# Eight splits of the gate weights and the order of the last sigmoids and roots, in the tail of a mixture-of-experts layer

**Profile.** One profiled execution on the slowest core, in us unless ns is written; L12 is line 12 of the kernel. 1 busy time (PEld: TensorE's weight loads), 2 busy tenths in 40 slices (PEclk: granted clock), 3 DMA queues, 4 the chain that ended last, 5 costly groups with the idle time before them and its releaser, 6 DMA issues.

```text
span 1114.7 us, 14857 instructions
## 1 busy us (share of the span) xinstructions
PE 1025.4 (92%) x4502; PEld 736.4 (66%) x4503; DVE 819.0 (73%) x1364; ACT 583.1 (52%) x812; POOL 191.8 (17%) x173
## 2 busy tenths in 40 slices
PE   4999687689978999999999999999999999988796
PEld 3787456567536677777777776777777777755384
DVE  6644877673678787887788787878877787854896
ACT  4223875512125566556556655655565566544546
POOL 3111210320011122122212211221221122111000
PEclk8999988699998999999999999999999999989798
DMA  7332020323217899999999988998898899976951
GB/s 215 108 100 76 1 76 0 127 119 132 95 35 315 306 354 374 361 360 367 364 350 369 349 353 347 343 358 331 349 353 328 345 370 371 394 314 258 390 192 76
DMA packets 69521, 290.60 MB, mean 261 GB/s; under 512 B 22384, under 2 KB 22896, under 8 KB 43376
## 3 DMA queue, kind: packets, MB, share of 16 engines
q1 hardware_dynamic: 50192, 255.54, 60.2%
q0 software_dynamic: 19008, 33.60, 8.0%
q10 hardware_dynamic: 288, 1.05, 0.3%
HBM read 286.97 MB, written 38.80 MB: 292 GB/s over the span
## 4 chain that ended last, share of the span: by engine, by line
PE 76%; DVE 15%; ACT 5%; issue 3%; DMA 0%; POOL 0%; DVEq 0%; ACTq 0%
PE PS L1978 21%; PE PS L1956 11%; PE PS L1958 11%; PE PS L1957 11%; PE PS L1943 5%; PE PS L1712 3%; PE PS L1713 3%; PE PS L1714 3%; PE PS L1966 2%; DVE wl L1025 2%; DVE h L1513 1%; DVE h L1512 1%; PE PS L1853 1%; PE PS L2046 1%; PE PS L1918 1%
## 5 line engine op out<-in xcount | busy, mean ns | idle before, releaser
L1330 DVE TENSOR_TENSOR ul<-RU,uh 128x2048 fp32r<-128x2048 f32 x132 | 296.6, 2289 | 48.2 <-ACT uh L853 48.2
L853 ACT ACTIVATE uh<-RU 128x2048 fp32r<-128x2048 f32 x132 | 246.2, 1926 | 5.1 <-issue 5.1
L1978 PE MATMUL PS<-WD,WK 128*128 128x512 f32 x528 | 240.2, 598 | 4.3 <-issue 3.9
L1956 PE MATMUL PS<-ul,xgh 128*128 128x512 f32 x528 | 213.5, 404 | 0.0
L1958 PE MATMUL PS<-uh,xgl 128*128 128x512 f32 x528 | 207.5, 393 | 0.0
L1957 PE MATMUL PS<-uh,xgh 128*128 128x512 f32 x528 | 206.4, 391 | 0.0
L1978 PEld LDWEIGHTS PS<-WD,WK 128*128 128x128 f32 x528 | 100.9, 191 | 106.3 <-issue 100.7
L1643 POOL DMA_INDIRECT routed<-WK,ixd x66 | 68.0, 1030 | 525.2 <-DVE WK L1346 496.1
L841 ACT ACTIVATE xgh<-PS 128x512 fp32r<-128x512 f32 x132 | 71.7, 595 | 96.0 <-PE PS L1943 95.9
L1346 DVE TENSOR_SCALAR WK<-PS,wgt 128x512 f32<-128x512 f32 x66 | 49.6, 751 | 93.4 <-PE PS L1978 93.4
L1958 PEld LDWEIGHTS PS<-uh,xgl 128*128 128x128 f32 x528 | 99.7, 189 | 22.2
(11 more groups left out here) (271 smaller groups left out, 1365.0 us busy)
## 6 DMA issues: line engine op xcount, KB each, us to landing
RU<-in_w_dram SPq DMA_DIRECT2D x132, 1024.0 KB, 7.9
WD<-in_w_dram SPq DMA_DIRECT2D x66, 1024.0 KB, 11.9
TL<-routed SPq DMA_DIRECT2D x16, 1024.0 KB, 7.4
wraw<-in_w_in_dram SPq DMA_DIRECT2D x20, 512.0 KB, 4.7
wraw<-in_w_out_dram SPq DMA_DIRECT2D x8, 512.0 KB, 4.6
TL<-in_w_ple_gate_dram SPq DMA_DIRECT2D x2, 2048.0 KB, 11.1
h<-in_x_dram SPq DMA_DIRECT2D x4, 512.0 KB, 6.9
swu<-in_ws_dram SPq DMA_DIRECT2D x2, 1024.0 KB, 5.9
```

The lines of the kernel that those rows point to most:

```text
L853: act.activation(up_half(uh[w][:, :], g), up_half(RU[:, w, :], g), ACT.Copy).then_inc(up_hi, 1)
L1330: v.tensor_tensor(up_half(ul[w][:, :], g), up_half(RU[:, w, :], g), up_half(uh[w][:, :], g), ALU.subtract).then_inc(up_lo, 1)
L1956: pe.matmul(up_bank(s % 2), xh, up_cols(ul[w][:, :], c), start=(c == 0), stop=False)
L1978: mm = pe.matmul(PS[:, 6 + n, :], hTe[:, s % 2, c, :], wdn[w][:, c, n * BANK:(n + 1) * BANK], start=(c == 0), stop=(c == FC - 1))
```

**Old kernel.**

- time, median of 3 runs: 1111.62 us (1111.08 to 1113.11)
- the profiled execution: 1116.29 us, span 1114.7 us
- mean granted TensorE clock: 0.962
- PE busy: 1025.4 us (92%)
- DVE busy: 819.0 us (73%)
- ACT busy: 583.1 us (52%)
- chain that ended last, whole span: PE 76%, DVE 15%, ACT 5%, issue 3%

**Task.**

```python
def rms_norm(x, g):
    y = x * lax.rsqrt(jnp.mean(x * x, axis=-1, keepdims=True) + EPS)
    return y * g

h = h + moe_ffn(rms_norm(h, ln_moe[l]), ...)      # 64 routed experts, top 8, and a shared one
ple_gate = jax.nn.sigmoid(rms_norm(h, ln_ple[l]) @ w_ple_gate[l])   # (512,1024) @ (1024,1024)
h = h + ple_gate * (p[l] @ w_ple_proj[l])                           # (512,256) @ (256,1024)
return rms_norm(h, ln_f)
```

**Patch.**

- In the last expert step, ScalarE splits chunks 0 to 3 of the gate weights ahead of that step's sigmoid, after the up products of the step before it have been read (`up_full`); VectorE makes their low parts ahead of that step's product.
- After the experts, ScalarE splits chunks 4 and 5, copies the two transposed tiles of `p`, splits chunks 6 and 7, and then copies the projection's 8 results. Before, chunks 4 to 7 stood between those copies. VectorE makes only four low parts here.
- At the end, ScalarE's last norm of tile 0 comes ahead of the sigmoid of unit 5, the root of tile 2 behind the sigmoid of unit 7, and the separate load of the root's table is gone. VectorE's order follows.

```diff
@@ ScalarE
+            def gate_hi_part(c):
+                eng.wait_ge(wpg_in[c // 4], 16)
+                act.activation(gate_hi[c // 4][:, c % 4, :], wpg[c // 4][:, c % 4, :], ACT.Copy, scale=gain_p[:, c:c + 1]).then_inc(wpg_hi, 1)
+
             def turn(e, s, first=False, last=False):
                 if not last:
                     tx(e + 1, (s + 1) % U)
                 if not first:
                     hidden_evac(e - 1, (s - 1) % U)
+                if last:
+                    eng.wait_ge(gain_p_in, 16)
+                    eng.wait_ge(up_full, STEPS - 1)
+                    for c in range(4):
+                        gate_hi_part(c)
...
-            eng.wait_ge(gain_p_in, 16)
-            gate_hi_part(0)
-            gate_hi_part(1)
+            for c in range(4, 6):
+                gate_hi_part(c)
             p_evac_(0)
             p_evac_(1)
-            gate_hi_part(2)
-            gate_hi_part(3)
-            for u in range(4):
-                proj_evac(u)
-                gate_hi_part(4 + u)
-            for u in range(4, NT * HALVES):
+            for c in range(6, KC):
+                gate_hi_part(c)
+            for u in range(NT * HALVES):
                 if u == NT * HALVES - 1:
                     eng.wait_ge(routed_done, 2)
                 proj_evac(u)
...
             sum_norm(3)
+            last_norm(0)
             gate(5)
-            last_norm(0)
             last_norm(1)
             gate(6)
-            last_norm(2)
+            eng.wait_ge(ple_done, HALVES * 3)
+            squares(3, 2)
             gate(7)
-            sqrt_table()
+            root(3, 2)
             last_norm(3)
@@ VectorE
+            def gate_low(c):
+                eng.wait_ge(wpg_hi, c + 1)
+                v.scalar_tensor_tensor(out=gate_lo[c // 4][:, c % 4, :], in0=wpg[c // 4][:, c % 4, :], scalar=gain_p[:, c:c + 1],
+                                       in1=gate_hi[c // 4][:, c % 4, :], op0=ALU.mult, op1=ALU.subtract).then_inc(wpg_lo, 1)
...
+                if left == 1:
+                    for c in range(4):
+                        gate_low(c)
                 act_mul(e, s)
...
-            for c in range(KC):
-                eng.wait_ge(wpg_hi, c + 1)
-                v.scalar_tensor_tensor(...).then_inc(wpg_lo, 1)
+            for c in range(4, KC):
+                gate_low(c)
...
             sum_root(3)
+            mean_square(3, 0)
             ple(4)
-            mean_square(3, 0)
-            ple(5)
             last_norm(0)
             mean_square(3, 1)
-            ple(6)
+            ple(5)
             last_norm(1)
             mean_square(3, 2)
+            ple(6)
+            ple(7)
             last_norm(2)
-            ple(7)
             mean_square(3, 3)
             last_norm(3)
```

More of the change, by code:

```diff
@@ L929, in _ @@
             eng.wait_ge(experts_done_v, 1)
-            def gate_hi_part(c):
-                eng.wait_ge(wpg_in[c // 4], 16)
-                act.activation(gate_hi[c // 4][:, c % 4, :], wpg[c // 4][:, c % 4, :], ACT.Copy, scale=gain_p[:, c:c + 1]).then_inc(wpg_hi, 1)
             def p_evac_(u):
@@ L1502, in _ @@
             eng.wait_ge(experts_done_a, 1)
-            for c in range(KC):
-                eng.wait_ge(wpg_hi, c + 1)
-                v.scalar_tensor_tensor(out=gate_lo[c // 4][:, c % 4, :], in0=wpg[c // 4][:, c % 4, :], scalar=gain_p[:, c:c + 1],
-                                       in1=gate_hi[c // 4][:, c % 4, :], op0=ALU.mult, op1=ALU.subtract).then_inc(wpg_lo, 1)
+            for c in range(4, KC):
+                gate_low(c)
             def choice_pair(t, g):
```

**Effect.** Run time went down by 0.69%.

The changed kernel takes 1103.63 us (median of 6 runs, 1102.05 to 1107.35) against 1112.09 us for the kernel before in the same runs (1111.08 to 1114.68). The ratio is 0.9931 with a 95% interval of 0.9912 to 0.9951: faster by 0.7%, between 5.4 and 9.8 us.

What follows compares the result with a forecast made beforehand. The prediction had VectorE set the pace at the head of the tail, TensorE waiting 6.19 us for the first sum; 7 to 8 us there and net 1.4 at the end sum to 9, giving 1102.6 us, range 1100.0 to 1106.0.

Steps and rivals of the forecast that it cites:

- Nothing lost: Last expert step: four early splits make the product some 1.8 us late, while TensorE is on down matmuls until 1019.2 us.
- the worst case in the prediction: Late weights hold the last step's sigmoid and product 6 us, 4 beyond slack; planes bound the sums: 1115 us; slower: 0.02.
- Now the projection is what TensorE ends last: Head of the tail: tile 0 summed by about 1043, projection ends 1045.1, gate matmuls start 1048.8 instead of 1054.64: 5.8 us.
- From there TensorE is full: From the first gate matmul TensorE has no gaps; a 0.9 us wait for VectorE goes, perhaps 1.4 of lower clock too.
- the forecast of 7 to 8 us for the head: Head of the tail: 5.8 us from earlier gate matmuls, a later wait of 0.9, perhaps 1.4 at the lower clock.
- The end: Kernel's end: unit 7's sigmoid, about 2 us late, follows TensorE at once; tile 2's row product slips in: net 1.4 us.

**Why the prediction was right, and where it was off.**

Times here are counted from the start of VectorE's last copy of an expert's result, called zero, with the length of the tail being that to the start of the last row product: 86.23 us before, 76.29 after, 9.94 less. The medians differ by 8.5 us, the ratio of 0.9931 (0.9912 to 0.9951) means 5.4 to 9.8. The forecast was 9 us less, 1102.6 with a range of 1100.0 to 1106.0; 1103.63 was measured.

**The main cause.** The kernel is faster because VectorE starts to add the experts' results to `h` 8.0 us sooner: 9.22 us instead of 17.23. Ahead of the additions VectorE makes the low parts of the gate weights, and before the change it waited there for the high parts, which ScalarE made between copies that wait for TensorE's projection. With the splits ahead of those copies, and four of them in the last expert step, the low parts end at 7.7 us instead of 17.3. That the place of the splits decides, and not only how many are left in the tail, was shown by two kernels that split four chunks early and differ only in where the other four stand, with a projection of 14.00 us in both. Behind the projection's first four copies the first gate matmul came at 26.49 us, behind its last four at 33.40 (before: 30.73); the latter kernel's time was 1.0019 times that of before (0.9992 to 1.0047), with four splits and four low parts fewer in the tail and with the new end. The Trainium skill, in "PSUM — Partial Sum Buffer", section "Engine vs sequencer instructions", says that the queues of ScalarE and VectorE are strict FIFO; the 12.85 us that VectorE stood idle in that last kernel, with the weights in place and ScalarE at the copies, agree.

**How much of it is the change.** The two profiled executions also differ in the clock of the projection: it took 16.62 us before, with a granted clock of 0.50 in its first 5 us, and 14.00 after, with 1.00. Before the change the projection's length goes straight into the start of the additions: with only the new end added to the kernel before, a projection of 15.70 us brought the first gate matmul at 29.81 us instead of 30.73. After the change it does so only when the projection is long: 22.89 us at 14.00, 23.18 at 15.42 and 23.46 at 15.70 (this one with half of each pair of planes left out). So at 15.70 us on both sides the first gate matmul comes 6.35 us sooner (29.81 to 23.46), and an estimate for 14.00 on both sides, from the same 0.92 us for 0.92, is 5.2 (28.1 to 22.9). So 1.5 to 2.6 of the 7.84 us between the two traces come with the projection's clock. Whether the change has a part in that clock is open: kernels with early splits had projections of 14.00 (three times), 15.42 and 15.70 us, those without 15.70 (twice) and 16.62. With 6.35 in place of 7.84, and 2.1 for the end, the sum is 8.45, where the medians differ by 8.5; with the interval of 5.4 to 9.8, so close a fit is partly chance.

**The order alone and the early splits.** With all eight splits in the tail, ahead of the copies, and the new end, the first gate matmul came at 26.27 us; with the splits left where they were before and the new end, at 29.81. The projection took 15.70 us in both, so the order alone is worth 3.5 us. The other 2.8 (26.27 to 23.46, again at 15.70 and with half of each pair left out) come from the four splits in the last expert step.

**"Nothing lost" in the last expert step: right in the profile of the changed kernel, not always.** The prediction had the product of that step 1.8 us late and within its slack. It was 1.0 us late, and the step took 13.54 us against 13.55. (The step's down matmuls end at 1019.46 in the trace before, not at 1019.2 as the prediction read, which leaves a little more slack.) Of five profiled kernels with the early splits two lost nothing, and three lost 0.6 to 0.9 us (14.18 to 14.48 us instead of 13.55) and had TensorE wait 0.3 to 0.7 us for the product. In the three the weights were on the way for 11.4 to 12.4 us, in the two for 10.3 to 11.5. The direction of the worst case in the prediction, weights that land late, is real; here it was worth under 1 us, and the 4 us of that case were not seen.

**"Now the projection is what TensorE ends last": this step missed.** The prediction took the projection to end at 1045.1 us on the clock of the trace before, from its 16.62 us, and the first gate matmul at 1048.8, which is 24.9 us from zero. It came at 22.89. The projection took 14.00 us, as its first 5 us ran at a granted clock of 1.00 (2.4 GHz) instead of 0.50 (1.2 GHz), and it began 0.38 us sooner (4.18 us from zero instead of 4.56). With that it was no longer the last to come: the planes were. The first pair landed 5.0 us after its issue, 1.5 us after the low parts were done, and VectorE went from it to the first split rows with hardly a gap. The term was forecast as 5.8 us and measured 7.84. Where the projection was longer, the step holds: in two kernels with 15.42 and 15.70 us the first gate matmul came 3.58 us behind its end (the forecast had 3.7 in that place), and VectorE waited 0.5 and 2.2 us for ScalarE, behind the last copy and a table load. An estimate from these numbers: in the changed kernel the planes bind when the projection takes less than 15.1 us (22.89 less 3.58 less its start at 4.18), the projection when it takes longer.

**"From there TensorE is full": this step missed.** The prediction let TensorE set the pace from its first gate matmul on, and counted a later wait of 0.9 us for VectorE as gained and perhaps 1.4 that the first gate unit lost at the lower clock. In both kernels the chain of waits stays on VectorE from the additions to the third tile's low part, 38.8 us before and 39.0 after, and only then goes over to TensorE. So the wait stayed, at 0.7 us, and the first gate unit, which ran at the lower clock in both (granted 0.50 and 0.51 in its first 3 us), was not on the chain. From the first gate matmul to the last it took 48.73 us before and after; in the two kernels in which the clock was higher there (0.66 and 0.73) it took 48.98 and 48.95. So nothing of the 0.9 and the 1.4 came. That the forecast of 7 to 8 us for the head still held with 7.84 is luck: the start of the gate was 2.0 better than forecast, mostly by the clock of the projection.

**The end: right in kind, 0.7 us too small.** The last sigmoid was to follow TensorE at once instead of 2 us late, and tile 2's row product to take back a part: net 1.4. Measured are 2.38 and 0.28, net 2.1. Before, ScalarE and VectorE held the chain of waits in the last 16.5 us ahead of the last sigmoid, with roots and sigmoids in turn and table loads between them; after, TensorE holds it up to its last matmul, and the sigmoid starts 0.42 us after the start of that one. With the new end alone in the kernel before, the last sigmoid started 0.43 us after the start of the last matmul (before: 2.80); with the old end put back behind the faster head, 2.80 again. So the two parts of the change do not depend on each other. The single moves inside the new end were not tested apart. In whole times the moved splits alone gave a ratio of 0.9957 (0.9935 to 0.9978), the new end alone 0.9980 (0.9956 to 1.0003), which is not clear of no change by itself. The table load that the last sigmoid lost took 1.28 us in the trace. The Trainium skill, "ScalarE: Activation LUTs", section "What ACT_TABLE_LOAD costs", gives about 1283 ns for the load, which agrees, and 2.66 us in all for a switch with a drain; here, before the change, a root of 0.20 us started at 1104.65, the table load at 1104.87 and the sigmoid at 1106.17, so that 1.3 us lie between the end of the root and the start of the sigmoid, and the measurement decides.

**What to carry to other kernels.**

An engine that works in program order should do what others wait for ahead of its copies out of PSUM that themselves wait for TensorE; look for small work of engine A that stands between waits for engine B while engine C idles on A. Idle stretches of ScalarE and VectorE inside the last pass of a loop, 5.1 us here, can take such work of the next stage, if its data have landed by then. At the end of a kernel, put the function that is on the critical path ahead of any other that needs another table.

**What the runs showed of the hardware.**

- The same projection of 32 matmuls took 14.00, 15.42, 15.70 or 16.62 us, by how long its start ran at a granted clock of 0.50. The idle time ahead of it was the same 2.0 us in executions that took 14.00 and 16.62, and 0.8 us in two others that took 14.00. So an estimate from one trace carried an error of up to 2.6 us in this stretch; what decides the moment of the fall was not tested.
- Single executions of one kernel differ much: the kernel before took from 1107.15 to 1120.39 us. The tails of two kernels, counted from a common event in the profile, told parts of 2 us from each other, where the whole times had intervals of 2 to 3 us to either side; but a tail also holds the clock of its own execution, worth up to 2.6 us here, so tails are best compared at equal length of the projection.
- While the planes come in, the DMA engines moved 411 GB/s from 1030 to 1066 us after the change. Before, it was 360 from 1041 to 1073, with dips to 248 GB/s (1052 to 1054) and 94 (1070 to 1072). A likely reason, not tested: VectorE gave the six buffers of the ring back later, so that the queue ran short of transfers.
